# Attention on three score banks with folded gates, and a mixer whose last head has tiles of its own

## The diff under test

Attention: three score banks and one bank for transposes (two and two before); scores, largest value, exponential and scaling each run one unit further ahead. The gate's product is gone: its rows now lie in the 64 partitions of the query and key tiles that belong to the pair's other head. The causal product takes its operands from tiles of type float32r. Mixer: the last head's scores go into four banks ahead of the squares of the head before; it has its own output and root tiles; fourteen rounded rows and both parts of the first output weight are made during the last head.

```diff
 # attention, TensorE
-                if g >= 2:
-                    pe.wait_ge(e_done, g - 1)
+                if g >= 3:
+                    pe.wait_ge(e_done, g - 2)
...
-                    pe.matmul(pS[:, g % 2, 0:n], fqk[:, h, t * P:n], fqk[:, 2, 0:n], start=True, stop=False)
                     pe.wait_ge(right_done, p // 2 * 2 + (h + 1))
-                    pe.matmul(pS[:, g % 2, 0:n], la["left"][:, t * P:n], right[:, h, 0:n], start=False, stop=False)
-                pe.matmul(pS[:, g % 2, t * P:n], keep["ident"][:, :], la["causal"][:, :], start=False, stop=True)\
+                    pe.matmul(pS[:, g % 3, 0:n], fq[:, h, t * P:n], fk[:, h, 0:n], start=True, stop=False)
+                pe.matmul(pS[:, g % 3, t * P:n], ident[:, :], causal[:, :], start=False, stop=True)\
                   .then_inc(s_done, 1)
...
-                if g >= 2:
-                    pe.wait_ge(pt_done, g - 1)
+                if g >= 1:
+                    pe.wait_ge(pt_done, g)
                 for c in range(g % TT + 1):
-                    last = pe.transpose(pT_[:, g % 2, c * P:(c + 1) * P], pr_[:, g % 2, c * P:(c + 1) * P],
+                    last = pe.transpose(pT_[:, c * P:(c + 1) * P], pr_[:, g % 3, c * P:(c + 1) * P],
                                         keep["ident"][:, :])
                 last.then_inc(t_done, 1)
-                scores(g + 2)
+                scores(g + 3)
                 values(g - 1)
 # attention, ScalarE
                 if g == 0:
                     exps(0)
-                exps(g + 1)
+                    exps(1)
+                exps(g + 2)
                 entries_before()
 # attention, VectorE
-                largest(g + 1)
+                    largest(1)
+                    scaled(0)
+                scaled(g + 1)
+                largest(g + 2)
                 entries_before()
...
+            for h, row in enumerate(gate_rows):
+                ch.link(dve.tensor_copy(fq[row, h, :], la["left"][row, :]))
 # mixer, ScalarE
             walk(act, step)
-            past_o(HEADS - 1)
-            root(HEADS - 1)
+            act.wait_ge(wo_in, 16)
+            act.activation(whl[:, 0], wo[:, :, :], ACT.Copy).then_inc(row_done, 1)
+            for k in range(HEADS - 2):
+                act.activation(hx[:, k], og[:, k], ACT.Copy)
+            past_o(HEADS - 1, last_o)
+            root(HEADS - 1, last_rs)
 # mixer, GpSimd
+            pool.wait_ge(row_done, 1)
+            pool.tensor_tensor(whl[:, 1], wo[:, :, :], whl[:, 0].bitcast(F32), ALU.subtract)
 # mixer, TensorE
+            def last_step(n, b):
+                pe.wait_ge(kq_done, n * NS + (NL0 - 1))
+                scores(n, b, 0)
+                scores(n, b, 1)
+                squares(n - 1)
+                short_scores(n, b)
+                for l in range(2, 5):
+                    scores(n, b, l)
+                turn_keys(n)
+                for l in range(5, NL):
+                    scores(n, b, l)
+                added_state(n)
+                mixed(n, b)
 # output product, ScalarE
-            high(0, 0, 0)
-            for k in range(kc):
+            if begun:
+                act.sem_inc(wh_done, 1)
+                act.sem_inc(rh_done, done)
+            else:
+                high(0, 0, 0)
+            for k in range(done, kc):
                 act.activation(rh[:, k], rhs[:, k, 0:tokens], ACT.Copy).then_inc(rh_done, 1)
```

More of the change, by code:

```diff
@@ L413, with product_phase @@
 ADA_COLS = 6 * D // 2 // KC
-def product_phase(nc, name, weight, kc, rhs, spans, finish, keep, ada=None, early=None, target=None, totals=()):
+def product_phase(nc, name, weight, kc, rhs, spans, finish, keep, ada=None, early=None, target=None, totals=(),
+                  begun=None):
     turns = D // P
@@ L429, in product_phase @@
         w = [None if early else ph.sb("w0", [P, kc, P])[:, :, :], ph.sb("w1", [P, kc, P])[:, :, :]]
-        wh, wl = ph.sb("wh", [P, 2, kc, P], F32R), ph.sb("wl", [P, 2, kc, P], F32R)
-        rh, rl = ph.sb("rh", [P, kc, tokens], F32R), ph.sb("rl", [P, kc, tokens], F32R)
+        done = begun["rows"] if begun else 0
+        wh = [begun["wh"] if begun else ph.sb("wh0", [P, kc, P], F32R)[:, :, :], ph.sb("wh1", [P, kc, P], F32R)[:, :, :]]
+        wl = [begun["wl"] if begun else ph.sb("wl0", [P, kc, P], F32R)[:, :, :], ph.sb("wl1", [P, kc, P], F32R)[:, :, :]]
+        rh = begun["rh"] if begun else ph.sb("rh", [P, kc, tokens], F32R)
+        rl = ph.sb("rl", [P, kc, tokens], F32R)
         aw = ph.sb("aw", [P, 2, ak, ADA_COLS if ada else 1])
@@ L496, in products @@
                 for s, (at, n) in enumerate(spans):
-                    last = pe.matmul(ps[:, b, s, 0:n], x[:, b, k, :], y[:, k, at:at + n],
+                    last = pe.matmul(ps[:, b, s, 0:n], x[b][:, k, :], y[:, k, at:at + n],
                                      start=k == 0 and j == 0, stop=k == kc - 1 and j == 2)
@@ L561, in low @@
                 pool.wait_ge(wh_done, m + 1)
-                pool.tensor_tensor(wl[:, b], w[b], wh[:, b].bitcast(F32), ALU.subtract).then_inc(wl_done, 1)
-            low(0, 0)
+                pool.tensor_tensor(wl[b], w[b], wh[b].bitcast(F32), ALU.subtract).then_inc(wl_done, 1)
+            if begun:
+                pool.sem_inc(wl_done, 1)
+            else:
+                low(0, 0)
             for k in range(by_dve, kc):
@@ L792, in _, with hgrn_phase @@
                                              op0=ALU.mult, op1=ALU.mult).then_inc(d_taken, 1)
-def hgrn_phase(nc, io, keep, hh, hl, og, w, w_in, masks, masks_in, ahead):
+def hgrn_phase(nc, io, keep, hx, whl, wo, wo_in, og, w, w_in, masks, masks_in, ahead):
     NS = len(LEVELS)
@@ L808, in hgrn_phase @@
     with Phase(nc, "hgrn") as ph:
-        wh, wl = ph.sb("wh", [P, 2, KC, P], F32R), ph.sb("wl", [P, 2, KC, P], F32R)
+        hh, hl = hx[:, 0:KC, :], hx[:, KC:2 * KC, :]
+        wh, wl = (whl[:, i].rearrange("p (b k) n -> p b k n", b=2) for i in range(2))
         sig, neg, fw, lf, b_ = (ph.sb(s, [P, T]) for s in ("sig", "neg", "fw", "lf", "b"))
@@ L843, in hgrn_phase, with bank_of @@
         flat = lambda a: a.rearrange("p a t -> p (a t)")
+        last_o, last_rs = e_[:, 0], e_[:, 1]
+        def bank_of(n, l):
+            if n is HEADS - 1:
+                return pp[:, l // 2 % 2, l % 2]
+            return pS[:, l % 2]
         def blocks(a, d, at):
@@ L1049, in scores @@
             def scores(n, b, l):
-                if l >= 2:
+                if n is not HEADS - 1 and l >= 2:
                     pe.wait_ge(sc_masked, n * NL + (l - 1))
+                elif n is HEADS - 1 and l >= 4:
+                    pe.wait_ge(sc_masked, n * NL + (l - 3))
+                elif n is HEADS - 1:
+                    pe.wait_ge(*((proj_taken, n * 4 + (GATE + 1)) if l < 2 else (vt_done, n + 1)))
                 if l >= NL0:
                     pe.wait_ge(kq_done, n * NS + l)
+                to = bank_of(n, l)
                 for j in range(TT):
@@ L1056, in scores @@
                     if l == 0:
-                        last = pe.matmul(pS[:, 0, j * P:(j + 1) * P], k[:, b, t], q[:, b, t], start=True, stop=True)
+                        last = pe.matmul(to[:, j * P:(j + 1) * P], k[:, b, t], q[:, b, t], start=True, stop=True)
                     else:
-                        last = pe.matmul(pS[:, l % 2, j * (P // 2):(j + 1) * (P // 2)], kq[:, l - 1, t],
+                        last = pe.matmul(to[:, j * (P // 2):(j + 1) * (P // 2)], kq[:, l - 1, t],
                                          seconds(kq[:, l - 1, t], LEVELS[l - 1]), start=True, stop=True)
@@ L1133, in step @@
                     turn_i(n + 1)
+            def last_step(n, b):
[11 more added lines that the diff above has]
+                mixed(n, b)
             norm.pe(pe)
-            walk(pe, step)
+            walk(pe, lambda n, b, ahead: step(n, b, ahead) if ahead else last_step(n, b))
             squares(HEADS - 1)
@@ L1196, in mask @@
                 if l == 0:
-                    dve.tensor_tensor(four(sm[:, :]), four(pS[:, 0, :]), masks[:, 0:1, :].to_broadcast([P, TT, P]),
+                    dve.tensor_tensor(four(sm[:, :]), four(bank_of(n, 0)), masks[:, 0:1, :].to_broadcast([P, TT, P]),
                                       ALU.mult).then_inc(sc_masked, 1)
@@ L1226, in states, with scaled @@
                 ins.then_inc(states_done, 1)
-            def scaled(n):
+            def scaled(n, o_=o_, rs=rs):
                 dve.wait_ge(root_done, n + 1)
@@ L1269, in _, with last_step @@
             norm.dve(dve, 0)
-            walk(dve, step, ch, 13)
-            scaled(HEADS - 1)
+            def last_step(n, b):
+                dve.wait_ge(o_done, n)
+                mask(n, 0)
+                mask(n, 1)
+                mask_short(n)
+                for l in range(2, NL):
+                    mask(n, l)
+                dve.sem_inc(sc_added, 1)
+                states(n, b)
+                scaled(n - 1)
```

(47 more changed lines are left out.)

58 lines of the change are left out of this document (33 added, 25 removed).

## The computation

```python
# recurrent mixer, per head: S_t = diag(f_t) S_{t-1} + k_t i_t^T, o_t = S_t^T q_t
o = o * lax.rsqrt(jnp.mean(o * o, axis=-1, keepdims=True) + EPS)
return (o.astype(h.dtype) * jax.nn.silu(gate)) @ w_out

# attention, 8 heads without and 8 heads with a forget gate fcum
sc = scores(q_i)                                             # q.k * scale
sc = sc + f_i[..., None] - fcum[:, :, None, :]               # gated heads only
sc = jnp.where(key_pos[None, :] <= q_pos[:, None], sc, -jnp.inf)
p = jax.nn.softmax(sc, axis=-1)
return jnp.einsum("bhqk,bhkd->bhqd", p, vf)
```

## The kernel as it stood

| stretch, us | TensorE | VectorE | ScalarE | GpSimd | granted clock |
|---|---|---|---|---|---|
| 1000 to 1050 (last heads of the mixer) | 39.71 | 38.87 | 18.27 | 16.65 | 0.89 |
| 1050 to 1100 (output product) | 38.10 | 43.26 | 18.51 | 26.80 | 0.84 |
| 1250 to 1300 (attention) | 46.47 | 28.34 | 16.13 | 11.12 | 1.00 |
| 1400 to 1450 (attention) | 47.93 | 21.82 | 18.58 | 11.02 | 1.00 |
| 1550 to 1600 (attention, its end) | 41.84 | 24.59 | 22.57 | 15.05 | 0.97 |
| 1700 to 1750 (experts) | 46.52 | 35.64 | 15.01 | 18.47 | 0.97 |

### Its profile

How to read it: one execution, slowest core, us unless ns; L and a number is a source line. 1 busy time by engine, 2 the same in 40 slices (tenths; PEclk the granted TensorE clock), 3 DMA queues, 4 the chain that set the end, 5 groups by cost and what they waited for, 6 DMA issues and landing times. The chain is left out here.

```text
span 2991.7 us, 36451 instructions
## 1 busy us (share of the span) xinstructions
PE 2458.1 (82%) x12336; PEld 1698.4 (57%) x12336; DVE 2116.3 (71%) x3985; ACT 1008.5 (34%) x2043; POOL 1197.0 (40%) x971
## 2 busy tenths in 40 slices
PE   5998979999999987999998898877776666767666
PEld 5998878999999876455566443332222222222222
DVE  6445855777777788454453777778887777888776
ACT  2222236666666432333343322222212222212221
POOL 1443536666666441011113334344444444344442
PEclk8999989999999988999999999988889898888898
DMA  3233632111111055010103899999999999999998
GB/s 103 82 95 100 190 99 63 58 57 56 56 56 56 15 168 177 17 33 8 29 1 103 347 412 417 417 416 401 421 421 418 390 421 421 421 391 421 421 421 337
DMA packets 271837, 668.51 MB, mean 223 GB/s; under 512 B 14021, under 2 KB 203626, under 8 KB 205914
## 3 DMA queue, kind: packets, MB, share of 16 engines
q0 software_dynamic: 73728, 536.90, 43.4%
q1 hardware_dynamic: 196986, 129.84, 14.8%
q10 hardware_dynamic: 992, 0.13, 0.0%
HBM read 664.74 MB, written 2.10 MB: 223 GB/s over the span
## 5 line engine op out<-in xcount | busy, mean ns | idle before, releaser
L2162 PE MATMUL peer_py<-peer_uv,peer_diag 128*128 128x512 f32 x1536 | 841.9, 696 | 348.0 <-ACT peer_diag L2076 337.2
L1839 POOL DMA_INDIRECT peer_uv<-k_peer_uv,peer_idx x512 | 508.1, 992 | 772.3 <-PE peer_py L2162 723.5
L2162 PEld LDWEIGHTS peer_py<-peer_uv,peer_diag 128*128 128x128 f32 x1536 | 321.2, 221 | 830.2 <-issue 821.5
L1951 DVE SCALAR_TENSOR_TENSOR peer_spare<-peer_uv,peer_hp 128x1024 bf16<-128x1024 f32 x512 | 622.4, 1217 | 240.1 <-DMA peer_uv<-k_peer_uv,peer_idx 239.7
L2068 ACT ACTIVATE peer_ga<-peer_a 128x2 f32<-128x2 f32 x256 | 52.0, 203 | 845.7 <-DVE peer_spare L1951 841.3
L897 POOL TENSOR_TENSOR hgrn_wl<-p2n_w,hgrn_wh 128x1024 fp32r<-128x1024 f32 x64 | 152.5, 2394 | 231.5 <-ACT hgrn_wh L934 231.5
L1030 PE MATMUL hgrn_pp<-p2n_hh,hgrn_wh 128*128 128x264 f32 x1024 | 219.3, 296 | 16.8 <-POOL p2n_hl L347 16.0
L1030 PE MATMUL hgrn_pp<-p2n_hl,hgrn_wh 128*128 128x264 f32 x1024 | 209.7, 286 | 0.0
L1030 PE MATMUL hgrn_pp<-p2n_hh,hgrn_wl 128*128 128x264 f32 x1024 | 209.6, 286 | 0.0
L2076 ACT ACTIVATE peer_diag<-keep_ident,peer_wt 128x128 f32<-128x128 f32 x384 | 140.1, 396 | 110.4 <-DVE peer_wt L1960 107.4
L752 POOL TENSOR_TENSOR pool_wl<-p1n_w,pool_wh 128x1024 fp32r<-128x1024 f32 (+1 forms) x48 | 100.4, 2092 | 179.8 <-ACT pool_wh L727 179.8
(11 more groups left out here) (392 smaller groups left out, 4811.7 us busy)
## 6 DMA issues: line engine op xcount, KB each, us to landing
p2n_w<-in_hgrn_w_in SPq DMA_DIRECT2D x64, 512.0 KB
p1n_w<-in_pool_w_in SPq DMA_DIRECT2D x32, 512.0 KB, 4.0
pool_out_aw<-in_w_ada SPq DMA_DIRECT2D x16, 768.0 KB, 4.7
hgrn_out_aw<-in_w_ada SPq DMA_DIRECT2D x16, 768.0 KB, 5.0
p_w<-in_w_pq SPq DMA_DIRECT2D x10, 1024.0 KB
pool_out_w<-in_pool_w_out SPq DMA_DIRECT2D x8, 1024.0 KB, 7.5
peer_uv<-k_peer_uv,peer_idx POOLq DMA_INDIRECT x512
p3a_wf<-in_w_in SPq DMA_DIRECT2D x12, 512.0 KB
```

Source lines behind the costliest of these rows:

```text
L1839: pool.indirect_dma_start(out=uv[:, n % DEPTH].rearrange("p w d -> p (w d)"), out_offset=None, in_=io["k_peer_uv"], in_offset=bass.Indirec ...
L1951: dve.scalar_tensor_tensor(out=spare[:, n % 2, :], in0=uv[:, n % DEPTH, 0, :], scalar=1.0, in1=hp[:, t % 2, :], op0=ALU.mult, op1=ALU.mult ...
L2162: last = pe.matmul(py[:, h * 512:(h + 1) * 512], diag[:, products(n) % DIAGS, :], uv[:, n % DEPTH, 1, h * 512:(h + 1) * 512], start=n % (P ...
```

## Expected

The prediction took TensorE to bound attention and DMA the untouched expert stage. From 2997.8 us it took 38 for attention and 12 for the mixer's tail, about 2948, set at 2950 for new waits, range 2936 to 2969 us.

## On the chip

New time over old: 0.9969, so close to no change.

The changed kernel took 2987.95 us (median of six runs, 2984.06 to 2989.13) against 2997.64 us before (six runs, 2991.62 to 2998.52): ratio 0.9969, interval 0.9956 to 0.9981. That is 9.7 us less, where 48 were forecast.

| stretch | before, us | after, us | difference |
|---|---|---|---|
| start to the output product | 1055.5 | 1050.1 | -5.4 |
| output product to the latent projections (1194.6; 1185.7) | 139.1 | 135.6 | -3.5 |
| latent projections to attention's first value projection (1258.5; 1249.7) | 63.9 | 64.0 | +0.1 |
| attention, to its output product (1577.2; 1568.3) | 318.7 | 318.6 | -0.1 |
| from there to the experts' first product (1669.3; 1660.7) | 92.1 | 92.4 | +0.3 |

A forecast was written before the change was run, and what follows sets the result against it.

The forecast's parts named there:

- a chance of 0.93: Whole kernel: faster by over 0.3% was given 0.93, within 0.3% 0.03, slower 0.04.
- the step from which most was forecast: Attention: TensorE bounds it, so work and waits taken off TensorE there shorten it, 38 us less.
- TensorE bounds attention, so what leaves TensorE there leaves the time: Attention, about 1210 to 1590 us: TensorE, busy 42 to 48 of every 50 us, sets the time; 38 us less.
- The gate's product at 0.53 us for 32 units and 0.13 us less for each causal product, 25 us: Attention: folding the gate into empty query and key rows saves 17 us, the one-pass causal product over 64 tiles 8 us.
- 13 of the 18.7 us of waiting for VectorE's scaled tile come back through the third bank: Attention, before the transposes: three score banks let VectorE's scaled tile be made a unit earlier, 13 us back.
- the single bank as the way to a slower kernel: Attention: 64 units each wait about 1.2 us for ScalarE's copy; 77 us return against 50, 3025 us; slower 0.04.
- The mixer's tail at 12 us, 4 from the last head and 8 from the output product: End of mixer: earlier scores and own tiles save 4 us net of copies; rounded rows and weight low part ready, 8 us.
- 2 us set aside for gains that turn into waits: Whole kernel: some of the gain should turn into waits, so about 2948 us became 2950.
- the 38 us forecast from attention: Attention: 17 us from folded gates, 8 from the causal product and 13 from waits for VectorE's scaled tile.

## Review

### Why the prediction was wrong

The main cause: TensorE alone did not pace attention, so the work that left it came back as idle time behind VectorE and ScalarE and as a slower clock. The folded gates and the one-pass causal product took about 31 us of work off TensorE (an estimate), and attention stayed at 318.7 us (318.8 before). TensorE's waits rose from 25.2 to 40.4 us, and its granted clock fell from 0.98 to 0.93, 6.4 us against 22.3 us of the stretch. With the lighter products alone, in the old arrangement of two score banks and two transpose banks, attention took 322.5 us: no gain without the new banks either. That the kernel is 0.3% faster at all, as was given a chance of 0.93, is the mixer's doing and not that of the step from which most was forecast.

- **"TensorE bounds attention, so what leaves TensorE there leaves the time": this step failed.** It was read from the busy share, 42 to 48 of every 50 us. The chain of a unit (one head by one tile of 128 queries; a pair of heads has eight) goes from TensorE through VectorE's largest score, ScalarE's exponential, VectorE's scaling and back to the transposes, and VectorE's queue also holds the next pair's norms and rotations, among them reciprocals of 3.34 us. With the reciprocals of the key norms taken over one column of 512 and the rest left out, and nothing else changed, the kernel took 2973.89 us instead of 2987.95, and the waits of 3.3 to 4.5 us ahead of the transposes of each gated pair's seventh unit fell to 0.2 us. TensorE's work was not worth nothing: with the old gate and causal products put back into the new banks attention took 326.8 us, 8 more than in the changed kernel.
- **The gate's product at 0.53 us for 32 units and 0.13 us less for each causal product, 25 us: the size was about right, if anything low.** Score, gate and causal product of 384 columns took 1.61 us from start to start; score and causal product now take 0.80. The stretch without waits and lost clock shrank by 31 us, a figure that the rounding of the clock makes uncertain by about 3 us.
- **13 of the 18.7 us of waiting for VectorE's scaled tile come back through the third bank: that wait did fall, to 2.7 us, and another took its place.** ScalarE's copy frees the only transpose bank, and ScalarE had an exponential of two units on ahead of it, which waits for VectorE: TensorE waited 26.2 us for that copy, in 12 waits. With the copy and the projections' steps on ScalarE put ahead of that exponential the kernel took 2976.26 us, 12 less. Of the waits that went, 7.1 us were for the queries' roots, and some 5 to 6 were short ones in the ungated pairs. The four long ones ahead of seventh units stayed: 15.6 us of waiting for the copy became 16.5 us of waiting for VectorE's tile, so VectorE had made these, and not the single bank. The prediction named the single bank as the way to a slower kernel, at 1.2 us in each of 64 units; it showed in 12 waits, and 15.6 of their 26.2 us were VectorE's.
- **The clock was left out of the sum.** Before, it was 0.98 over attention and nothing in the change was priced against it. In the changed kernel it falls to half for some microseconds behind each of eight long waits (four of 1.8 us for the queries' roots, four of 3.3 to 4.5 ahead of seventh units): behind one of 4.1 us it was 0.63 in 1459 to 1464 us, where 1454 to 1459, which held more than half of that wait, was still at 1.00. In 1499 to 1504 us, with waits of 1.6 and 1.4 us, it stayed at 1.00. The Trainium skill, TensorE: Matmul & The Clock Gate, Part 1: The HAM clock gate, says that "the default state is throttled, and activity releases the throttle", with a full and a half rate. The trace agrees: two passes of 256 columns are modelled at 0.60 us before and at 1.06 us behind such a wait. With spare products put into the idle time, six of 512 columns in each gated pair, the clock was 0.99 and the kernel took 2979.79 us, 8.2 less than without them. The old products had done this service as well as their own: with them gone and the old banks kept, the clock over attention was 0.92.
- **The mixer's tail at 12 us, 4 from the last head and 8 from the output product: right in kind, 7.3 us measured.** VectorE's last step of the last head ended 2.9 us earlier (1049.42 us, 1052.36 before), but 1.6 of these were there when the mixer began, so the last head gave about 1.3 of the 4. From that end to the first output product it was 0.7 us instead of 3.1, and the output product ran 3.5 us shorter: 5.9 of the 8. What the new copies cost the last head was underrated, as the last section shows; and the low parts, at 1.7 us each instead of 2.1, still end last.
- **2 us set aside for gains that turn into waits: far too little.** In attention it was 15 us of waits and 16 of clock.

What stays open: each of the three causes was lifted by itself, for 12 us (order on ScalarE), 14 us (VectorE's reciprocals) and 8 us (clock), and no run lifted two of them together. So it is not shown how the 31 us divide between them, nor whether the 38 us forecast from attention would come with all three gone.

### What to carry to other kernels

A busy share of 0.92 (293 of 319 us here) did not make TensorE the bound of the stretch: follow one unit round its loop and see whether the engine's waits would grow by what is taken off it, since waits in the trace of before (25 us here) already say that another engine sets some of the steps. Price TensorE's clock with every product that is removed: where it idles behind another engine, less work can halve the rate of the work that is left (0.98 to 0.93 over the stretch here). When buffers are traded (three score banks for one transpose bank), look at the queue of the engine that frees the scarce one, and put that step ahead of the work that runs further in advance (12 us here).

### What the hardware showed that was not expected

Spare products made the kernel faster: 24 useless products of 512 columns, an estimated 22 us of TensorE's time by the 3.70 us that four of them took in one wait, and the kernel was 8.2 us shorter.

In the mixer's last head one addition on VectorE took ten times its time, beside GpSimd's low part of the output weight. Timeline of the changed kernel:

```profile
1030.49 0.42 DVE L1254 TENSOR_TENSOR hgrn_sm<-hgrn_sm,hgrn_prod 128x256 f32<-128x256 f32 x1
...
1030.71 4.60 POOL L947 TENSOR_TENSOR p_whl<-p_wo,p_whl 128x2048 fp32r<-128x2048 f32 x1 [14.10 <-ACT p_whl L1034]
...
1031.40 4.19 DVE L1254 TENSOR_TENSOR hgrn_sm<-hgrn_sm,hgrn_prod 128x256 f32<-128x256 f32 x1
...
1037.33 0.76 PE L1131 MATMUL hgrn_pS<-hgrn_sm,hgrn_vt 128*128 128x128 f32 x2 [4.94 <-DVE hgrn_state L1267]
```

The same addition takes 0.42 us just before. The mask ahead of it, started at 1030.94 us beside the same GpSimd operation, kept its 0.42 us; it reads its scores from PSUM, the addition both operands from SBUF. The addition ended when the GpSimd operation did (1035.59 against 1035.31 us), and TensorE waited 4.94 us for the states behind it. The Trainium skill, GPSIMD Engine Reference, 1. Specifications, names contention with VectorE's instructions that have two inputs in SBUF, and the trace agrees, with 4.19 us for 0.42. So the weight's low part, moved off the start of the output product, was paid for in the last head with about 3.8 us, an estimate from these rows, as no run left it out. It had held VectorE before, too: one low part of the rows, 1.8 us in the median, took 4.66 us at 1055.39 us beside the same GpSimd operation.
